# Residual copied to the output in memory, scaled rows added by accumulating transfers

## The edit

The residual no longer goes to the core's own memory. SyncE copies the input `xT` to the output `yT` within device memory, after its last weight load. VectorE only multiplies. GpSimd waits for that copy ahead of its last three sums of squares, and after the sum of each window it issues three transfers from `yb` that add into `yT`.

```diff
-        xres = at("xres", [P, KT_N, TOK], F32, slots_base)
...
-            sp.wait_ge(s_ml, len(MERGED))
-            sp.dma_start(xres[:, :, :], xT).then_inc(s_xr, 16)
-            for w in range(NW):
-                for i, (lo, hi) in enumerate(Y_ROWS):
-                    sp.wait_ge(s_yo, 3 * w + i + 1)
-                    r = slice(lo, hi)
-                    sp.dma_start(yT[:, r, w * WIN:(w + 1) * WIN], yb[:, r, w * WIN:(w + 1) * WIN]).then_inc(s_out, 16)
-
+            sp.wait_ge(s_u, 24)
+            sp.dma_start(yT, xT).then_inc(s_xr, 16)
             sp.wait_ge(s_out, 16 * 3 * NW)
...
-                for i, (lo, hi) in enumerate(Y_ROWS):
+                for lo, hi in Y_ROWS:
                     V.tensor_tensor(y[:, lo:hi, :], y[:, lo:hi, :], yrs[w][:, None, :].broadcast_to([P, hi - lo, WIN]),
-                                    ALU.mult).then_inc(s_yg, 1)
-                    dve.wait_ge(s_yg, 3 * w + i + 1)
-                    if w == 0:
-                        dve.wait_ge(s_xr, 16)
-                    V.tensor_tensor(y[:, lo:hi, :], y[:, lo:hi, :], x[:, lo:hi, :], ALU.add).then_inc(s_yo, 1)
+                                    ALU.mult).then_inc(s_yo, 1)
...
             for k in range(1, KT_N - 2):
                 for w in range(NW):
                     add_square(k, w)
+            pool.wait_ge(s_xr, 16)
             for w in range(NW):
                 add_square(KT_N - 2, w)
+                for i, (lo, hi) in enumerate(Y_ROWS):
+                    pool.wait_ge(s_yo, 3 * w + i + 1)
+                    G.dma_start(yT[:, lo:hi, w * WIN:(w + 1) * WIN], yb[:, lo:hi, w * WIN:(w + 1) * WIN],
+                                accum_op=ALU.add).then_inc(s_out, 16)
```

More of the change, by code:

```diff
@@ L485, in build @@
         s_yr = sem("y_rstd")
-        s_yg = sem("y_scaled")
         s_yo = sem("y_done")
@@ L1695, in _ @@
             for w in range(NW):
-                y, x = yb[:, :, w * WIN:(w + 1) * WIN], xres[:, :, w * WIN:(w + 1) * WIN]
+                y = yb[:, :, w * WIN:(w + 1) * WIN]
                 dve.wait_ge(s_yr, w + 1)
                 dve.wait_ge(s_ev, OUT_W0 + 20 + 2 * w)
-                for i, (lo, hi) in enumerate(Y_ROWS):
+                for lo, hi in Y_ROWS:
                     V.tensor_tensor(y[:, lo:hi, :], y[:, lo:hi, :], yrs[w][:, None, :].broadcast_to([P, hi - lo, WIN]),
-                                    ALU.mult).then_inc(s_yg, 1)
-                    dve.wait_ge(s_yg, 3 * w + i + 1)
-                    if w == 0:
-                        dve.wait_ge(s_xr, 16)
-                    V.tensor_tensor(y[:, lo:hi, :], y[:, lo:hi, :], x[:, lo:hi, :], ALU.add).then_inc(s_yo, 1)
+                                    ALU.mult).then_inc(s_yo, 1)
         @block.gpsimd
```

## What the kernel has to compute

```python
xn = rms_norm(x, g_pre)
h = xn @ w_in
...
merged = jax.nn.sigmoid(gate_a + b_a) * u_a + jax.nn.sigmoid(gate_b + b_b) * u_b
y = (x.astype(jnp.float32) + rms_norm((merged @ w_out).astype(jnp.float32), g_post)).astype(x.dtype)
```

## Baseline

| what | before |
|---|---|
| time, median of 3 | 1127.31 us |
| the profiled execution's own time | 1126.27 us |
| its span | 1124.5 us |
| PE, DVE, ACT, POOL busy | 95%, 58%, 51%, 14% |
| the chain that ended last | PE 75%, DVE 10%, ACT 10%, issue 3%, DMA 1% |
| moved by DMA | 84.86 MB, mean 75 GB/s |

### Profiler output for the unedited kernel

How to read it: one execution, slowest core, us unless ns; L and a number is a source line. 1 busy time by engine, 2 the same in 40 slices (tenths; PEclk the granted TensorE clock), 3 DMA queues, 4 the chain that set the end, 5 groups by cost and what they waited for, 6 DMA issues and landing times.

```text
span 1124.5 us, 16695 instructions
## 1 busy us (share of the span) xinstructions
PE 1067.8 (95%) x6302; PEld 984.4 (88%) x6302; DVE 648.3 (58%) x1139; ACT 573.2 (51%) x1263; POOL 153.1 (14%) x148
## 2 busy tenths in 40 slices
PE   3999899999899999899999899999999999999995
PEld 2898778998778998778998778999999999999994
DVE  6856697377797377797287797245423212353117
ACT  4447884367784367884367885546022232252222
POOL 2211102012102011102011102000201100111210
PEclk9999999999999999999999999999999999999998
DMA  6014022115021124021124021125111111111144
GB/s 248 13 65 133 20 82 70 40 50 167 20 94 57 41 74 143 20 94 57 41 87 130 20 94 57 41 70 215 39 38 50 45 38 38 43 52 38 38 188 168
DMA packets 41455, 84.86 MB, mean 75 GB/s; under 512 B 2080, under 2 KB 22176, under 8 KB 41248
## 3 DMA queue, kind: packets, MB, share of 16 engines
q1 hardware_dynamic: 40800, 81.43, 21.7%
q10 hardware_dynamic: 576, 2.36, 0.6%
HBM read 67.27 MB, written 16.52 MB: 75 GB/s over the span
## 4 chain that ended last, share of the span: by engine, by line
PE 75%; DVE 10%; ACT 10%; issue 3%; DMA 1%; SPq 0%; ACTq 0%; DVEq 0%
PE bank L629 51%; PE bank L919 9%; DVE E L1482 3%; PE bank L711 2%; ACT E L1133 2%; ACT SPH L1145 2%; PE bank L741 2%; ACT E L1128 2%; DVE E L1486 1%; DVE xw L1454 1%; PE bank L697 1%; ACT RT L1150 1%; PE bank L639 1%; PE bank L816 1%; PE bank L861 1%
## 5 line engine op out<-in xcount | busy, mean ns | idle before, releaser
L629 PE MATMUL bank<-xl,wh 128*128 128x384 f32 x1344 | 458.1, 341 | 6.8 <-DVE xl L1450 6.8
L629 PE MATMUL bank<-xh,wh 128*128 128x384 f32 x1344 | 456.4, 340 | 5.6 <-ACT xh L1100 3.7
L629 PE MATMUL bank<-xh,wl 128*128 128x384 f32 x1344 | 458.3, 341 | 0.0
L629 PEld LDWEIGHTS bank<-xh,wh 128*128 128x128 f32 x1344 | 254.1, 189 | 13.8 <-issue 11.9
L629 PEld LDWEIGHTS bank<-xl,wh 128*128 128x128 f32 x1344 | 253.9, 189 | 11.7 <-DVE xl L1450 8.3
L629 PEld LDWEIGHTS bank<-xh,wl 128*128 128x128 f32 x1344 | 254.3, 189 | 4.9 <-issue 2.3
L1044 ACT ACTIVATE slot<-bank,ngate 128x384 f32<-128x384 f32 x48 | 27.7, 577 | 184.6 <-PE bank L629 182.0
L1275 DVE CAST wh<-wr 128x1024 fp32r<-128x1024 f32 x64 | 43.7, 682 | 102.7 <-PE bank L629 100.1
L1277 DVE TENSOR_TENSOR wl<-wr,wh 128x1024 fp32r<-128x1024 f32 x64 | 95.8, 1497 | 2.2
L1482 DVE SCALAR_TENSOR_TENSOR E<-E,bank 128x512 f32<-128x512 f32 (+3 forms) x96 | 52.9, 551 | 48.5 <-ACT E L1133 48.3
L1145 ACT ACTIVATE SPH<-E 128x512 fp32r<-128x512 f32 (+2 forms) x80 | 45.4, 567 | 54.5 <-DVE E L1486 35.3
(11 more groups left out here) (214 smaller groups left out, 1609.4 us busy)
## 6 DMA issues: line engine op xcount, KB each, us to landing
wr<-wch SPq DMA_DIRECT2D x64, 512.0 KB, 3.6
KTc<-ckT SPq DMA_DIRECT2D x4, 2048.0 KB, 8.6
Vc<-cv SPq DMA_DIRECT2D x4, 2048.0 KB, 8.1
xw<-xT SPq DMA_DIRECT2D x6, 768.0 KB, 10.1
graw<-gated SPq DMA_DIRECT2D x8, 576.0 KB, 7.8
xres<-xT SPq DMA_DIRECT2D x1, 4608.0 KB, 15.2
yT<-yb SPq DMA_DIRECT2D x6, 576.0 KB, 3.0
okT<-kT ACTq DMA_DIRECT2D x4, 576.0 KB, 3.0
```

The source lines that it names most:

```text
L629: i = nc.tensor.matmul(CH[n % 2][:, 0:WIN], weights[:, k, :], rows[:, k, w * WIN:(w + 1) * WIN], start=(m == 0), stop=(m == 23))
```

## Expected

Matmuls bound the kernel until 1105 us, then VectorE's passes and the last store. Three waits of 5, 5.5 and 5 us plus 3.5 us at the end, less 4.8 us saved, gave 14 us more: 1141.5 us, range 1133 to 1156.

## Measured

The edit cost 1.6% of the run time.

The kernel after took 1146.07 us (median of 4 runs, 1144.01 to 1147.51), against 1127.32 us for the kernel before beside it: a ratio of 1.0165, 95% interval 1.0147 to 1.0183. It is slower by 18.75 us. The profiled execution has a span of 1142.2 us against 1124.5 us, 17.7 us more.

A forecast was written before the change was run, and what follows sets the result against it.

The forecast's parts named there:

- The tail behind the last matmul: End of the kernel, behind matmuls that bound it until 1105 us: VectorE's passes to about 1121.6 us, last store 3 us later.
- halving VectorE's passes: Last window: three adds fewer (1.36 + 1.36 + 0.96 us) and a start 1.1 us earlier, about 4.8 us off the path.
- TensorE waits for GpSimd's sums for windows 1 and 2: GpSimd's sums stand behind the previous window's three transfers: stalls of 5 to 6 us for window 1, 5 us for window 2.
- The estimate of 1 to 2 us for an issue on GpSimd: Each transfer issue on GpSimd takes 1 to 2 us, estimated from its 1.01 us pass, so window 1's sum ends about 1104 us.
- TensorE waits for window 0's sum: GpSimd sums window 0's squares only after the copy, which has 18 us: a stall of 5 us.
- a copy of 23 us: The copy within memory, issued at 1070.17 us, also writes its bytes back: estimated 15 to 30 us, likely 23.
- The last issue and its landing: At the end, GpSimd's last issue costs 1.5 us more than SyncE's and its landing perhaps 2 us more.
- the forecast's reason for its 2 us: At the end, the last transfer's landing reads the destination too, perhaps 2 us more.
- the total of 14 us: Whole kernel: 5 + 5.5 + 5 + 3.5 - 4.8 = 14 us more, 1141.5 us.
- what would make the kernel faster than before: Queued transfers not delaying GpSimd's sums, a copy quick as the load: kernel ends at about 1124.5 us; faster given 3%.

## Looking back

### Why the prediction was right, and which terms were not

The kernel after took 18.75 us more than the kernel before, and one cause outweighs the rest: GpSimd works its program in order, and its sum of squares for windows 1 and 2 stood behind three transfers that waited for VectorE's multiplied rows of the window before (window 1's sum began at 1103.59 us, where the third issue ended). TensorE waited 5.4 and 5.2 us for it, and was granted 0.52 of its full clock over 3.33 us behind the first wait and 0.55 over 4.00 us behind the second. With the sums moved ahead of the transfers, and nothing else changed, the kernel took 1130.91 us instead of 1146.07 us, and TensorE did not wait for GpSimd. The rest is the adding transfer, which lands late: with transfers of the same queue that overwrite the output, in place of adding to it (which leaves the residual out), that kernel took 1124.45 us, against 1127.12 us for the kernel before beside it.

Point by point:

- The tail behind the last matmul bounds the end, and halving VectorE's passes shortens it by 4.8 us. Right for the passes: with the adds gone and the rows stored plainly by SyncE (which leaves the residual out), VectorE was done 3.5 us after the last root instead of 8.35 us. But the kernel was only 3.8 us under the kernel before, as from the last pass to the end it took 4.0 us instead of 2.9. SyncE's last store landed in 3.5 us instead of 2.4, most likely because the three stores of a window now follow each other more closely: the last pass began 1.27 us behind the one before it, where the last group had begun 2.7 us behind.
- TensorE waits for GpSimd's sums for windows 1 and 2, which stand behind the transfers of the window before. Right, in mechanism and size: 5.5 and 5 us forecast, 5.4 and 5.2 measured. The estimate of 1 to 2 us for an issue on GpSimd held: 1.43 us as a median, against 0.37 us on SyncE.
- TensorE waits for window 0's sum, which stands behind the copy in memory. Mis-sized: 5 us forecast from a copy of 23 us; it took 17.1 us, against the 15.2 us of the load, and the sum was ready 0.65 us before TensorE read it. The copy cost 2 us more than the load, not 8. The wait exists, but is small: where the copy took 18.1 us TensorE waited 0.3 us, and where it took 19.3 us, 1.5 us. The 23 us was the author's estimate, midway between 15 and 30 us. That the copy writes its bytes back as well does show, with 21.23 MB written to HBM in the run after against 16.52 MB before, but the 17.1 us are 276 GB/s from issue to landing.
- The last issue and its landing cost 1.5 and 2 us more than SyncE's. Mis-sized: from the last root to the end the kernel took 14.2 us, and 7.5 us with the same passes and SyncE's plain stores, so GpSimd's queue and the adding together cost 6.7 us, not 3.5. The forecast took the landing for one transfer's latency and added 2 us; here three transfers in a row move near 200 GB/s when they add, and near 370 GB/s when they overwrite, so the last landed after 9.7 us. Whether a read of the destination, the forecast's reason for its 2 us, is what slows them was not shown: the profiles count 67.27 MB read from HBM with adding and with overwriting alike.
- TensorE's clock was not in the sum at all: behind two waits of over 5 us the granted clock was 0.52 and 0.55 of full speed, and the work there took 3.7 us more (1.79 and 1.95) than where TensorE did not wait. With TensorE kept busy by matmuls of no use until 0.5 and 0.3 us ahead of GpSimd's sums, the granted clock was 1.00 there and the kernel took 1142.33 us, 3.7 us less by the medians and 3.3 us by the traces.

That the total of 14 us came as near to 18.75 us as it did is in part luck, as its misses offset each other. In the traced executions 5 us forecast for the copy never came, 3.7 us of clock and 3.2 us of issue and landing came unforecast, and the shorter tail gave 1.1 us less. With the 0.45 us at the start that leads to 17.7 us, the difference of the two spans. The further 1 us between the medians is not accounted for; it is less than the spread of the kernel after's own runs (3.5 us), and a longer copy in those that were not traced could be part of it.

The prediction also said what would make the kernel faster than before, 1124.5 us: sums that the transfers do not delay and a copy as quick as the load, with some 2 us of slower landing. With the sums ahead of the transfers TensorE waited for neither, and the kernel was still 3.8 us slower than before: the adding costs 6.5 us, more than the shorter tail gives.

### What to carry to other kernels

Before a transfer is given to an engine that also computes, look at what stands behind it in that engine's program and who reads it: here a 1 us sum that nobody had waited for became the path, and putting it ahead of the transfers was worth 15 us. Price an adding transfer by its rate, with the transfers queued ahead of it, and by what follows it: here it stood at the end of the program, where nothing hid its landing, and cost 6.5 us. Whether it pays where its landing is hidden was not tried.

### What the runs showed of the hardware

- Adding transfers of rows of 1536 bytes moved 3216 packets for 4.72 MB: one for each of the 3072 rows, and 144 under 512 bytes; overwriting ones on the same queue moved 1200. The rates were near 200 and near 370 GB/s. The issue itself took GpSimd 1.43 us adding and 0.76 us overwriting, where SyncE's took 0.37 us. SyncE's plain stores of a window had as many packets as the adding ones (1072 for 1.57 MB) and still moved near 370 GB/s, so the number of packets alone does not halve the rate, at least on SyncE's queue; what does on GpSimd's was not tried.
- A copy of 4.7 MB within device memory landed in 17.1 to 19.3 us in five executions, 2 to 4 us slower than the load of the same bytes into the core (15.2 us).
- Waits of TensorE of 5.4 and 5.2 us cost 1.8 and 2.0 us more in the work behind them, about a third of their own length again. In that work the granted clock was 0.52 and 0.55 of full speed.
